# The modulation weights spread over the attention stage, in an encoder layer on eight cores

### What is the reference?

```python
def _modulate(x, shift, scale):
    return _ln_stats(x) * (1.0 + scale) + shift

# one layer, DEPTH = 1, x is (512, 2048), all float32
mod = cond @ w_ada + b_ada                       # cond = silu(c); six rows of 2048
sh1, sc1, g1, sh2, sc2, g2 = jnp.split(mod, 6, axis=-1)
u = _modulate(x, sh1, sc1)
# _hybrid_mixer(u, ...):
proj = u @ w_in + b_in
gb, gc, hin, q, k, v, o, gates = jnp.split(proj, offsets, axis=-1)
y_conv = gb * _short_conv(gc * hin, conv_w, conv_b)       # width 3 over tokens
h = _mlstm_bidir(q, k, v, gates)                          # 4 heads, both directions
y_m = sigmoid(o) * layer_norm_per_head(h) * norm_w
y = concatenate([y_conv, y_m]) @ w_out
x = _post_norm(ALPHA * x + g1 * y, ln1_w, ln1_b)
u = _modulate(x, sh2, sc2)
y = _peer(u, ...)          # queries u @ wq, top 16 of 128 x 128 experts for 8 heads,
                           # rows of peer_u dotted with u, rows of peer_v summed
x = _post_norm(ALPHA * x + g2 * y, ln2_w, ln2_b)
```

### What does the change do?

The order of loads and of TensorE's work is new from the key weights on: pieces of g1 stand between the key weights' columns, sc2 between the four score blocks, sh2 between the blocks of the weighted sum, half of g2 after the output projection, and its last eight pieces behind both halves of the query weights. The ring has 14 slots, and from the second half of the query weights on four of them go to the gathers. The chunks of hin and gc are projected together (64 own tokens in two column groups, the two neighbouring tokens of all four chunks in four narrow groups). The gates use four column groups and a sum of the four parts. The own tokens' decay factors are picked by a small matmul instead of a masked product of 1024 columns. The six modulation rows lie in one tile together with their biases, so that no bias matmul opens a row.

```diff
-LOADS = (ada_loads("sc1") + ada_loads("sh1") + chunk_loads("q0", "kt") + ada_loads("g1") + pair_loads("o0", "o1")
-         + ada_loads("sc2") + pair_loads("v0", "v1") + chunk_loads("hin0", "hin1") + ada_loads("sh2", 0, 8)
-         + chunk_loads("gc0", "gc1") + pair_loads("gb0", "gb1") + ada_loads("sh2", 8) + pair_loads("out0", "out2")
-         + pair_loads("out1", "out3") + pair_loads("wq0", "wq2") + pair_loads("wq1", "wq3") + ada_loads("g2"))
+def quad_loads(*chunks):
+    return [(c, q) for q in range(PARTS) for c in chunks]
+def key_loads():
+    return [load for i in range(KD // 2) for load in
+            ([("kt", i // 2)] if i % 2 == 0 else []) + ada_loads("g1", 2 * i, 2 * i + 2)]
+LOADS = (ada_loads("sc1") + ada_loads("sh1") + chunk_loads("q0") + key_loads() + ada_loads("sc2") + pair_loads("o0", "o1")
+         + ada_loads("sh2") + pair_loads("v0", "v1") + quad_loads("hin0", "hin1", "gc0", "gc1") + pair_loads("gb0", "gb1")
+         + pair_loads("out0", "out2") + pair_loads("out1", "out3") + ada_loads("g2", 0, 8) + pair_loads("wq0", "wq2")
+         + pair_loads("wq1", "wq3") + ada_loads("g2", 8))
-SLOTS = 12
-JOINS = {0: list(range(8)), LOAD[("hin0", 0)]: [8, 9], LOAD[("sh2", 0)]: [10, 11]}
+SLOTS = 14
+JOINS = {0: list(range(8)), LOAD[("hin0", 0)]: [8, 9, 10, 11], LOAD[("gb0", 0)]: [12, 13]}
+LEAVES = {LOAD[("wq1", 0)]: 4}
...
-            for k in range(KD):
-                pe.wait_ge(ut_made, k + 1)
-                mm = pe.matmul(out, wg_pad[:, k, :], u_t[:, k, :], start=k == 0, stop=k == KD - 1)
+            for i in range(KD // 4):
+                pe.wait_ge(ut_made, 4 * i + 4)
+                for c in range(4):
+                    mm = pe.matmul(out[32 * c:32 * c + 32, :], wg[:, 4 * i + c, :], u_t[:, 4 * i + c, :],
+                                   start=i == 0, stop=i == KD // 4 - 1)
...
             for i in range(KD // 2):          # key columns folded into the query
...
                 finish(mm)
+                add_ada("g1", 2 * i, 2 * i + 2)
-            for i in range(2):
-                out = claim(f"s{i}")
...
-                add_ada("g1", 8 * i, 8 * i + 8)
+            score(0)
...                                            # transposes of the gates: "cols"
+            add_ada("sc2", 0, 4)
+            score(1)
+            pe.wait_ge(cols_made, 1)
+            pe.wait_ge(hot_made, 1)
+            out = claim("sel")[0:16, 0:OWN]
             for n in range(NT):
-                pe.wait_ge(picker_made, n + 1)
-                for q in range(2):
-                    mm = pe.matmul(outs[q], ones[:, :], picker[n % 2][:, 8 * q:8 * q + 8, :].rearrange("p c t -> p (c t)"),
+                mm = pe.matmul(out, cols[:, n, 0:2, :, :].rearrange("p q d h -> p (q d h)"), own_hot[:, n, :],
+                               start=n == 0, stop=n == NT - 1)
+            add_ada("sc2", 4, 8)
...
+            score(2)
+            add_ada("sc2", 8, 12)
+            score(3)
+            add_ada("sc2", 12)
-            project_pair("o", ("o0", "o1"), own_rows, bias=True)
+            project_pair("o", ("o0", "o1"), own_rows, bias=True, parts=(0, 2))
             pe.wait_ge(pw_made, 2)
...
+            project_pair("o", ("o0", "o1"), own_rows, bias=True, parts=(2, 4))
-            add_ada("sc2", 0, 8)
             pe.wait_ge(pn_made, 1)
             for i in range(KD // 2):
-                if i == 4:
-                    add_ada("sc2", 8)
...
+                add_ada("sh2", 2 * i, 2 * i + 2)
...
-            project("hin0")
-            project("hin1")
-            add_ada("sh2", 0, 8)
-            project("gc0")
-            project("gc1")
+            project_quad()
...
-            add_ada("sh2", 8)
...
             project_pair("outB", ("out1", "out3"), lambda k: y_t[:, k, :])
+            add_ada("g2", 0, 2)
             fold_stats("fold_z1", 1)
+            add_ada("g2", 2, 4)
             fold_stats("fold_x1", 2)
+            add_ada("g2", 4, 8)
...                                            # both halves of the query weights
-            add_ada("g2")
+            add_ada("g2", 8)
```

More of the change, by code:

```diff
@@ L95 @@
 BIASED = ["q0", "o0", "o1", "hin0", "hin1", "gc0", "gc1", "gb0", "gb1"]
[L98 to L102, removed]
+JOBS = ([f"xt{k}" for k in range(KD)] + [f"halo{i}" for i in range(3)] + ["sc1", "sh1", "q0", "gates", "qt", "gsum"]
+        + [f"g{i}" for i in range(KD // 2)] + ["cols", "s0", "sel", "own_m", "own_e", "s1", "den", "o"]
+        + [f"pu{i}" for i in range(KD // 2)] + ["hv0", "hv1", "g1r0", "g1r1", "hin", "gc", "hl", "sc2r0", "sc2r1",
+                                                "sh2r0", "sh2r1", "ln1w0", "ln1w1", "ln1b0", "ln1b1", "gb", "ct", "ht",
+                                                "gbt", "yt", "outA", "outB", "fold_z1", "fold_x1", "ut0", "ut1",
                                                 "wqA", "qtA", "keyA", "ln2w0", "ln2w1", "ln2b0", "ln2b1",
@@ L178, in build_layer @@
     sk_d = dram("subkeys", [P, 2 * PH, NK])
-    ln_d = [dram(n, [D]) for n in ("ln1_w", "ln1_b", "ln2_w", "ln2_b")]
+    ln_d = dram("ln", [NC, 4, CH])
     pu_d = dram("peer_u", [NE, D])
@@ L193, in build_layer @@
         XN, UT, GT, PR, V = base + 64 * KB, base + 96 * KB, base + 128 * KB, base + 144 * KB, base + 152 * KB
-        slot_at = [base + 8 * KB * i for i in range(8)] + [XN, XN + 8 * KB, UT, UT + 8 * KB]
+        slot_at = [base + 8 * KB * i for i in range(8)] + [XN + 8 * KB * i for i in range(4)] + [UT, UT + 8 * KB]
         slots = [at(f"slot{s}", [P, PART_K, CH], slot_at[s]) for s in range(SLOTS)]
@@ L202, in build_layer @@
         og, conv = at("og", [P, CH], UT + 16 * KB), at("conv", [P, 8, OWN], UT + 18 * KB)
-        hin, ch = at("hin", [HALO, 2 * CH], UT + 20 * KB), at("ch", [HALO, 2 * CH], UT + 24 * KB)
+        hin, ch, hl = (at(n, [P, CH], UT + (20 + 2 * i) * KB) for i, n in enumerate(("hin", "ch", "hl")))
+        hl_t = at("hl_t", [P, 4, 2, 2], UT + 26 * KB)
         gb, tap = at("gb", [P, CH], UT + 28 * KB), at("tap", [P, 8, OWN], UT + 30 * KB)
@@ L239, in build_layer @@
         p_w = at("p_w", [P, NT, 2, HT], PR)
-        picker = [at(f"picker{i}", [P, 16, OWN], PR + 4 * KB * i) for i in range(2)]
-        wg = at("wg", [P, KD, 16], PR)
+        own_rows16 = at("own_rows16", [16, 16, OWN], PR)
+        wg, gate_part = at("wg", [P, KD, 32], PR), at("gate_part", [P, T], PR + 2 * KB)
         norm_row = at("norm_row", [P, 2 * DV], PR)
@@ L244, in build_layer @@
         sk_t = at("sk_t", [P, 2 * PH, NK], PR)
-        stage = [at(f"stage{i}", [1, D], V + 8 * KB * i) for i in range(2)]
-        ada_stage = {v: stage[i % 2] for i, v in enumerate(ADA)}
+        mods = at("mods", [P, 7, CH], V)
+        sel, gate_sum = at("sel", [P, NC, OWN], V + 14 * KB), at("gate_sum", [P, P], V + 15 * KB)
         u2_twice = at("u2_twice", [P, D], V)
@@ L383, in _ @@
                 elif s >= 8:
-                    sp.wait_ge(job_done, JOB["pu7" if s < 10 else "hv1"] + 1)
+                    sp.wait_ge(job_done, JOB["pu7" if s < 12 else "hv1"] + 1)
                 dst = slots[s][:, :, :]
@@ L430, in _ @@
                 s = n % G_SLOTS
[L431 to L437, removed]
+                if n < G_SLOTS - 1:
+                    await_used(pool, sorted(LAST_USE)[n])
+                elif n < G_SLOTS:
+                    pool.wait_ge(job_done, JOB["keyB"] + 1)
                 else:
@@ L501, in _ @@
             copied("q0", q_kept, q_tok[:, :], bank("q0")[:, 0:CH // 2], scale=DK ** -0.5)
+            copied("gates", gate_part_kept, gate_part[:, :], bank("gates"))
             copied("qt", qt_kept, q_t[:, :, :].rearrange("p (h c) t -> p h c t", h=2),
@@ L683, in _ @@
                               b_k[:, :].unsqueeze(2).to_broadcast([P, HEADS, OWN]), ALU.mult).then_inc(qbk_made, 1)
+            ready("gsum")
+            for g in range(4):
+                order.mark(dve.tensor_scalar(gate_t[:, g, :], bank("gsum")[32 * g:32 * g + HEADS, :],
+                                             b_gate[32 * g:32 * g + HEADS, :], None, ALU.add))
+            order.settle()
+            dve.sem_inc(bank_free[BANK["gsum"]], 1)
+            dve.sem_inc(gate_step, 1)
             dve.wait_ge(gate_act, 1)
@@ L702, in _ @@
             dve.sem_inc(bank_free[BANK["cols"]], 1)
-            for n in range(NT):
-                if n >= 2:
-                    dve.wait_ge(own_used, n - 1)
-                dve.tensor_tensor(picker[n % 2][:, :, :], own_hot[:, n, :].unsqueeze(1).to_broadcast([P, 16, OWN]),
-                                  cols[:, n, 0:2, :, :].rearrange("p q d h -> p (q d h)").unsqueeze(2).to_broadcast([P, 16, OWN]),
-                                  ALU.mult).then_inc(picker_made, 1)
+            dve.sem_inc(cols_made, 1)
+            ready("sel")
+            order.link(dve.tensor_tensor(own_rows16[:, :, :], bank("sel")[0:16, 0:OWN].unsqueeze(1).to_broadcast([16, 16, OWN]),
+                                         ident[0:16, 0:16].unsqueeze(2).to_broadcast([16, 16, OWN]), ALU.mult))
```

(98 more changed lines are left out.)

203 lines of the change are left out of this document (94 added, 109 removed).

### What does the profiler show before the change?

The page is one execution under the profiler, slowest core; times in us unless marked ns, Lnnn a source line. Parts: engine busy times, 40 slices in busy tenths (PEclk is TensorE's granted clock), DMA queues, the critical chain, the costliest instruction groups (busy, mean ns, idle before and its releaser), DMA issues.

```text
span 1027.0 us, 8683 instructions; the slowest of 8 cores (1011.6 to 1027.0 us)
## 1 busy us (share of the span) xinstructions
PE 691.2 (67%) x2802; PEld 257.6 (25%) x2802; DVE 271.2 (26%) x423; ACT 155.9 (15%) x347; POOL 178.4 (17%) x156
## 2 busy tenths in 40 slices
PE   0767599999899999966739623564645555555553
PEld 0403057563167422212223100111111111111111
DVE  4000001304311100010033781233323233333333
ACT  0720042102012100010022120211110111111111
POOL 3000000000000000000000121565444433444300
PEclk9966579887778899888969855767666666665667
DMA  8999995399999999999999999899999999999993
GB/s 261 344 345 343 325 345 172 104 316 320 322 338 339 340 345 335 342 338 342 342 340 342 336 339 338 267 331 344 345 331 340 341 336 337 340 342 338 337 340 116
DMA packets 46609, 326.96 MB, mean 318 GB/s; under 512 B 6102, under 2 KB 6294, under 8 KB 6944
## 3 DMA queue, kind: packets, MB, share of 16 engines
q1 hardware_dynamic: 26157, 189.56, 54.8%
q0 software_dynamic: 18688, 134.26, 38.4%
q10 hardware_dynamic: 1721, 2.59, 0.9%
HBM read 325.86 MB, written 0.52 MB: 318 GB/s over the span
## 4 chain that ended last, share of the span: by engine, by line
DMA 51%; PE 39%; issue 3%; another core or an unknown queue 2%; DVE 2%; ACT 1%; POOL 1%; SPq 1%; DVEq 0%; ACTq 0%; POOLq 0%
DMA gathered<-peer_v,expert 30%; DMA slot<-w_ada 15%; PE ps L988 7%; DMA slot<-w_out 6%; PE ps L940 6%; PE ps L972 6%; PE ps L1117 3%; PE ps L1077 3%; PE ps L1205 3%; PE ps L1134 2%; PE ps L1065 1%; PE ps L1051 1%; PE ps L960 1%; PE ps L1095 1%
## 5 line engine op out<-in xcount | busy, mean ns | idle before, releaser
L1205 PE MATMUL ps<-gathered,diag 128*64 128x512 f32 x512 | 201.4, 932 | 160.0 <-DMA gathered<-peer_v,expert 159.9
L869 DVE SCALAR_TENSOR_TENSOR gathered<-gathered,u_twice 128x2048 f32<-128x2048 f32 x64 | 146.7, 2293 | 261.0 <-DMA gathered<-peer_u,expert 258.5
L940 PE MATMUL ps<-slot,cond 128*1 128x512 f32 x768 | 130.0, 806 | 111.1 <-DMA slot<-w_ada 111.1
L443 POOL DMA_INDIRECT gathered<-peer_u,expert x64 | 86.7, 1354 | 340.0 <-DVEq L861 183.3
L1205 PEld LDWEIGHTS ps<-gathered,diag 128*64 128x64 f32 x512 | 49.9, 192 | 311.6 <-issue 311.6
L443 POOL DMA_INDIRECT gathered<-peer_v,expert x64 | 81.2, 1269 | 81.4 <-PE ps L1205 45.7
L940 PEld LDWEIGHTS ps<-slot,cond 128*1 128x1 f32 x768 | 17.5, 88 | 213.4 <-issue 212.9
L426 POOL DMA_DIRECT2D stage<-b_ada x4 | 2.0, 497 | 367.8 <-PE ps L960 244.5
L972 PE MATMUL ps<-slot,u_own 128*66 128x512 f32 x128 | 57.5, 608 | 0.0
L589 ACT ACTIVATE acts<-dots 128x1 f32<-128x1 f32 x64 | 12.9, 202 | 292.5 <-DVEq L872 292.3
L988 PE MATMUL ps<-slot,y_t 128*64 128x512 f32 x128 | 34.0, 680 | 16.5 <-DMA slot<-w_out 16.5
(11 more groups left out here) (215 smaller groups left out, 478.1 us busy)
## 6 DMA issues: line engine op xcount, KB each, us to landing
slot<-w_ada SPq DMA_DIRECT2D x96, 1024.0 KB, 20.6
slot<-w_in SPq DMA_DIRECT2D x44, 1024.0 KB, 16.9
slot<-w_out SPq DMA_DIRECT2D x16, 1024.0 KB, 33.0
slot<-w_q SPq DMA_DIRECT2D x16, 1024.0 KB, 29.8
xn<-x_nat SPq DMA_DIRECT2D x4, 1024.0 KB, 12.8
slot<-w_kt SPq DMA_DIRECT2D x4, 1024.0 KB, 22.7
sk_t<-subkeys ACTq DMA_DIRECT2D x1, 1024.0 KB, 10.9
gathered<-peer_u,expert POOLq DMA_INDIRECT x64, 42.0
```

The costliest lines, as they stand in the source:

```text
L443: pool.indirect_dma_start(gathered[s][:, :], None, (pu_d if table == "u" else pv_d)[:, :], bass.IndirectOffsetOnAxis(ap=expert[:, j:j + 1] ...
L869: order.link(dve.scalar_tensor_tensor(gathered[s][:, :], gathered[s][:, :], 1.0, u2_twice[:, :], ALU.mult, ALU.mult, accum_out=dots[:, j:j ...
L940: mm = pe.matmul(ps[32 * c:32 * c + 1, ADA_BANK, :], cond[:, k:k + 1], w[:, c, :], start=k == 0 and v not in bias_in, stop=k == KD - 1)
L1205: mm = pe.matmul(outs[c], diag[:, j % DIAGS, :], gathered[s][:, c * CH:(c + 1) * CH], start=j == 0, stop=j == PICKS - 1)
```

### How long did it take before?

| | |
|---|---|
| median of 3 runs | 1026.68 us |
| the profiled execution, its own time | 1028.78 us |
| its span on the slowest core (core 1) | 1027.0 us |
| spans of the eight cores | 1011.6 to 1027.0 us |
| TensorE busy, mean granted clock of core 1 | 691.2 us (67%), 0.747 |
| VectorE, ScalarE, GpSimd busy | 271.2, 155.9, 178.4 us |
| moved by DMA | 326.96 MB, mean 318 GB/s |

### Faster or slower?

The edit saved 2.3% of the run time.

The kernel after takes 1001.45 us (median of 10 runs, 997.57 to 1003.37), against 1028.67 us for the kernel before beside it. The ratio is 0.977, 95% interval 0.974 to 0.980: about 24 us faster, inside the forecast range, and 7 us above the 994 that was forecast. The kernel before spreads widely, 1020.1 to 1039.8 us in these runs. In some executions the cores of one die show a lower granted clock and the time is one to two per cent longer; every ratio leaves these out and the medians keep them, so the two don't agree to the microsecond.

The account below looks back on a forecast made before the run. The prediction took the weight and table stream as the bound, 327 MB at 341 GB/s being 959 us. From 1027 us it took 31 us (attention stage) and 2 us (gaps before the gathers): about 994 us, range 984 to 1007.

Parts of the forecast that it names:

- The kernel is bound by its weight and table stream: Whole kernel: 327 MB at 341 GB/s is 959 us; nearly all other time is where the queue stands still.
- It stands still because slots are held: 154 to 200 us, 118 GB/s: loads wait for slots of key weights or w_ada pieces used only after the scores.
- TensorE must keep up; it just fits: 137 to 345 us: about 199 us of matmul stand against 72 pieces of 1 MB, some 221 us of transfer.
- 31 of 36 us back: 137 to 345 us: of 36 us lost transfer about 31 return, the rest staying as short waits around the scores.
- 199 us of work with 221 us of transfer: 137 to 345 us: TensorE's matmul after the change against the transfer of 72 pieces of 1 MB.
- The merged hin/gc projection gives nothing by itself: hin/gc projection: the merge saves TensorE time, but behind the stream, so nothing by itself.
- much of 57.5 us: hin/gc projection: TensorE time the merged projection was expected to save.
- 2 us at the gathers: Before the gathers: closing small gaps gives 2 us more.
- The g2 pieces ahead of the query weights fill a time when the queue runs anyway: g2 loads around the query weights: eight pieces behind both halves still cover the choice of experts.
- The feared other side, a low granted clock: TensorE, waiting between pieces, gets 1.2 instead of 2.4 GHz; the 31 us are lost again, time near 1030 us.
- the 65 us: Score, output and p·x matmuls at half speed under the low clock: some 65 us more.

### Why was the prediction right, and which term was off?

**The main cause.** The gain comes from the weight queue no longer standing still in the attention stage. Between 137 and 345 us the eight cores moved 291 GB/s on average before and 327.5 after; at the stream's full rate of 341 GB/s that is 22 us of transfer, of about 24 us by the ratio. It takes two parts of the change together. With the stage's old order put back alone, everything else kept, the kernel took 1024.1 us against 1001.4 beside it, and moved 293 GB/s there; up to 6 of these 22.8 us can come from a wait for ScalarE ahead of the scores that this kernel alone has. With the new order kept and about 19 us of TensorE work put back ahead of the scores and the weighted sum (and some in the hin/gc projection), it took 1019.5 us and moved 308 GB/s. Beside the same runs of the kernel before, each alone is within about 0.6% of it (ratios 0.995 and 0.994) and both together give 2.7% (0.973); on another chip, where the whole change was not measured, the short work with the old order was worth more (0.985). The 14 slots, the earlier gathers and the joined bias rows were kept in both of these kernels and never taken out alone. What they give without the new order lies within the 2 us by which the kernel with the old order beat the one before, or up to 8 with that wait taken off; what they add to the new order is not known. A slot comes free when TensorE reaches its piece, so both what stands ahead of a piece and how long it takes decide when the queue may go on.

**"The kernel is bound by its weight and table stream": right.** After as before a stretch that nothing holds back, 400 to 480 us, moves 338 to 343 GB/s on the eight cores, and the sum of the queue's losses accounts for the difference of the spans, 23.2 + 6 against 28.4 us. The Trainium skill, DMA: Bandwidth & Descriptors, Specifications, puts the limit of HBM per core at about 358 GB/s. The traces agree in that no long stretch exceeds it; what this program reaches is 5% less.

**"It stands still because slots are held": right.** The stretch 154 to 200 us moved 118 GB/s before and 268 after on the slowest cores, 135 and 292 on average, with the bytes of the whole kernel the same (326.96 and 327.10 MB).

**"TensorE must keep up; it just fits": right in kind, and this is the term that was mis-sized.** The forecast wanted 31 of 36 us back and left 5 for short waits around the scores. The trace of the slowest core shows 12.8 us left and 23.2 won, and 12.4 of the 12.8 lie ahead of 200 us, not around the scores. The saving of the gates and the picker was right: 14.0 us of gate matmuls became 4.4 and 10.0 us of the picker 2.6 (core 1 of both), 17 us together, less 1.3 for adding up the gates' parts. What was missed is when the work is there to be done. From 129 us, where the last piece of sh1 is used, to 162 us TensorE turns the row into columns and does the query, the gates and the transposes, and frees only the four slots of the query weights (core 2). At 341 GB/s the queue could load more than ten pieces in that time, so with eight slots it runs dry: core 1 moved 5 GB/s from 160 to 165 us. How deep this hole is goes with the granted clock. In two executions of the kernel after, the eight cores whose gates ran at a clock of 0.81, in 4.4 us, moved 268 to 289 GB/s from 154 to 200 us; the eight at 1.00, in 3.6 us, moved 292 to 316. After the hole it is TensorE that waits for data, at a low granted clock (0.71 mean in 154 to 200 us, where it was 0.93), so the key matmuls of one step take up to 3.7 us instead of 2.3. Using four g1 pieces ahead of the gates closed that hole (333 GB/s on average), and part of the loss came back behind 200 us, 332 GB/s for 340; of some 8 us about 3 were won in transfer. Comparing 199 us of work with 221 us of transfer as two totals was too kind by 8 us.

**"The merged hin/gc projection gives nothing by itself": supported, and its saving was overrated.** That the forecast spoke of "much of 57.5 us" was wrong: its 16 steps take 2.87 us each, 46 us, 12 less than before. Adding 0.9 us of matmuls to 12 of these steps left that stretch at 342 GB/s.

**"2 us at the gathers": right on average, too small for the slowest core.** From 560 to 700 us that core moved 339 instead of 324 GB/s, about 6 us; the means of the eight cores, 337.9 and 333.6, make 1.8 us. With the attention stage's old order put back they stayed, at 338.0 GB/s; which part of the change brings them was not tested.

**"The g2 pieces ahead of the query weights fill a time when the queue runs anyway": wrong.** Since the stream now arrives earlier, the query weights would fill all 14 slots during the second normalisation. With all of g2 behind them the queue moved 46 GB/s for 10 us on the slowest core of one trace, and 308 and 321.5 GB/s instead of 342 over 480 to 560 us in two, 7.7 and 4.8 us of transfer. The kernel took 1.7 us more in a direct comparison, which is not clear of the spread of four runs each. So half of g2 ahead of the query weights keeps a stop from opening; what that is worth in time is not settled.

**The feared other side, a low granted clock: seen in small.** It fell to 0.5 (1.2 GHz) for stretches between 175 and 210 us, where TensorE waits between pieces; from 200 to 345 us, with the scores and the weighted sum, it was 0.92 on average on the slowest core and 0.87 to 0.95 on all eight, so the 65 us were not paid.

### What carries over to other kernels?

Where weights stream through a ring of slots, look for stretches in which the engine that uses them frees fewer slots than the queue could load, counting the ring as a reserve (here eight slots of 1.05 MB, 25 us at 341 GB/s), and spread work that frees slots over the whole stretch: a spread that stops half way moves the hole to the next block. Then compare the user's work with the transfer step by step, not as totals, and shorten the work that stands ahead of held slots; the same saving in a stretch that waits for data anyway is worth nothing. When the stream gets ahead, look at the next place where the user pauses, since a new stop can open there.

### What did the runs show of the hardware?

Four column groups at once paid in full for float32: the gates' 16 products of 128 rows with 512 columns took 14.0 us at full width and 3.64 us in four groups of 32 columns, both at a granted clock of 1.00, 3.8 times less. Repeated three times in a row they took 10.51 us, 3.5 each, 4.0 times less. At a clock of 0.81, on the other four cores, they took 4.41 us. The Trainium skill, TensorE: Matmul & The Clock Gate, in the section Why this matters for your kernels, tells of 2.38 times for three such groups; the trace, with four, points the same way.

```profile
147.51 14.00 PE L1051 MATMUL ps<-u_t,wg_pad 128*128 128x512 f32 x32
148.59 3.64 PE L1083 MATMUL ps<-u_t,wg 128*32 128x512 f32 x32
```

The kernel before varied by 20 us within its ten runs and the kernel after by 6. The transfer of the attention stage goes with the granted clock, in both kernels. Before, cores 0 and 1 of the profiled execution had a granted clock of 0.83 from 137 to 345 us and moved 283 and 282 GB/s, the other six 0.91 to 0.94 and 290 to 297. After, the four cores with 0.82 to 0.85 moved 320 to 327 GB/s and the four with 0.86 to 0.89 moved 329 to 333; in a second execution the order was looser, 319 to 332 below 0.86 and 327 to 337 from there on. A queue that waits on TensorE's longest unbroken blocks would pay for a low clock; that this is why the kernel before varies more is not shown.
